# Input projection: who reads the results, sums, and splits the weights; and rows loaded ahead of the norm

### What does this kernel compute?

```python
def layer(x, c, w_ada, b_ada, w_in, g_out, w_out, ln1_g, ln1_b, w1, w2, ln2_g, ln2_b, mix_fn):
    mod = (jax.nn.silu(c) @ w_ada + b_ada)[:, None, :]
    sh1, sc1, g1, sh2, sc2, g2 = jnp.split(mod, 6, axis=-1)
    u = layer_norm(x) * (1 + sc1) + sh1
    aq, ak, av, bq, bk, bv, cq, ck, cv, cf = jnp.split(u @ w_in, IN_SPLITS, axis=-1)
...
    o = jnp.concatenate([group_rms(oa), group_rms(ob), group_rms(oc)], axis=-1) * g_out
    x = layer_norm(ALPHA * x + g1 * (o @ w_out)) * ln1_g + ln1_b
    u = layer_norm(x) * (1 + sc2) + sh2
    f = jnp.square(jax.nn.relu(u @ w1)) @ w2
    x = layer_norm(ALPHA * x + g2 * f) * ln2_g + ln2_b
```

### What does the change do?

In the input projection VectorE reads all results from PSUM; ScalarE sums the products and makes the high parts of chunks 2 to 9; GpSimd makes their low parts and the products, now of 22 conditioning tiles in place of 21 (VectorE has 10 in place of 11). The lists of work are put in a new order, and two small TensorE steps of the gates move to later query tiles. The rows that the norm after the MLP adds go to a buffer of their own (`mlp_x`, over the rows' high and low parts) and are loaded in the last step of the MLP block, as are the first three `w_ada` chunks of layer 1, whose others follow through three buffers. The semaphores are cleared with one instruction on a range.

```diff
-ADA_B = 21
+ADA_B = 22
...
+        mlp_x = at("mlp_rows", U0, [P, NTT, D])
+        ada_r = [at(f"w_ada_r{s}", U0 + 36864 + 8192 * s, [P, CW]) for s in range(3)]
...
         def sp_chunks(sp, l, first=0, last=None):
-            for s in range(ADA_PE[l])[first:last]:
-                sp.dma_start(ada_w[s][:], io["w_ada_k"][l, s]).then_inc(ada_ch[min(s, ADA_PE[0])], 16)
+            for n in range(ADA_PE[l])[first:last]:
+                if l == 0:
+                    sp.dma_start(ada_w[n][:], io["w_ada_k"][l, n]).then_inc(ada_ch[n], 16)
+                else:
+                    if n >= 3:
+                        sp.wait_ge(ada_mm, sum(ADA_PE[:l]) + n - 2)
+                    sp.dma_start(ada_r[n % 3][:], io["w_ada_k"][l, n]).then_inc(ada_ch[n % 3], 16)
...
-        def mlp_rows_loaded(sp, l, first, last):
+        def mlp_rows_loaded(sp, first, last):
 
             for t in range(first, last):
-                sp.dma_start(x_all[0:rows_of(t), t, :], scr_x1[t * P:t * P + rows_of(t), :]).then_inc(row_x[t], 16)
+                sp.dma_start(mlp_x[0:rows_of(t), t, :], scr_x1[t * P:t * P + rows_of(t), :]).then_inc(row_x[t], 16)
...
-                        mlp_rows_loaded(sp, l, 0, 2)
                         second_norm(sp, l - 1)
-                        mlp_rows_loaded(sp, l, 2, NTT)
-                        sp_chunks(sp, l, 0, 2)
                         begin_sp(sp, l)
-                        sp_chunks(sp, l, 2)
-                        chain_stores(sp, 0, lambda t: x_rows(l, t), 0, NTT)
+                        for t in range(NTT):
+                            if t + 3 < ADA_PE[l]:
+                                sp_chunks(sp, l, t + 3, t + 4)
+                            chain_stores(sp, 0, lambda t: x_rows(l, t), t, t + 1)
...
+                    def low_parts(n):
+
+                        c, w = width(n), n % 2
+                        pool.wait_ge(pool_step, 2 * n + 1)
+                        pool.tensor_tensor(w_lo[w][:, 0:c], raw[w][:, 0:c], w_hi[w][:, 0:c].bitcast(F32), ALU.subtract)\
+                            .then_inc(pool_step, 1)
+                        pool.wait_ge(pool_step, 2 * n + 2)
+                        pool.sem_inc(w_ready, 1)
+                        pool.sem_inc(raw_free, 1)
+
                     def products(first, last):
 
                         for i in range(first, last):
...
                         pool.wait_ge(b_c, 32)
                     pool.wait_ge(t_lo, KT + 1)
                     products(0, 2)
+                    done = 2
                     for n in range(2, IN_CH):
-                        pool_weights(pool, n, 1)
+                        low_parts(n)
                         if n < 8:
-                            products(4 * n - 6, min(4 * n - 2, ADA_B))
+                            products(done, done + (4, 4, 3, 4, 4, 1)[n - 2])
+                            done += (4, 4, 3, 4, 4, 1)[n - 2]
...
+                    def high_part(n):
+
+                        c, w = width(n), n % 2
+                        act.wait_ge(raw_in[w], (n - w) * 8 + 16)
+                        act.wait_ge(w_used, n + 1)
+                        act.wait_ge(pool_step, 2 * n)
+                        act.activation(w_hi[w][:, 0:c], raw[w][:, 0:c], ACT.Copy).then_inc(pool_step, 1)
+
                     load_tile(0)
                     load_tile(1)
                     read_turned_rows(act, 0, 8, 0)
-
-                    def read(n, m, done, dst, scale):
-                        act.wait_ge(b_mm, done)
-                        if m == 1:
-                            act.sem_inc(w_used, 1)
-                        act.activation(dst, lin[m], ACT.Copy, scale=scale).then_inc(b_ev, 1)
-
-                    def tile(i):
-                        return qk[:, i, :].rearrange("p (b c) -> p b c", c=NB)
-
...
+                    sums(0, 2)
+                    high_part(2)
+                    sums(2, 8)
+                    high_part(3)
+                    sums(8, 16)
+                    high_part(4)
+                    sums(16, 23)
+                    high_part(5)
+                    sums(23, 30)
+                    high_part(6)
+                    sums(30, 38)
+                    high_part(7)
+                    act.wait_ge(b_gdve, 5)
+                    act.activation(g_e[:], g_u[:], ACT.Exp, scale=-1.0).then_inc(b_gact, 1)
+                    sums(38, 42)
+                    act.wait_ge(b_gdve, 8)
+                    act.activation(g_l[:], g_u[:], ACT.Ln).then_inc(b_gact, 1)
+                    act.wait_ge(b_gact, 2)
+                    act.activation(g_u[:], g_l[:], ACT.Exp, scale=-1.0).then_inc(b_gact, 1)
+                    sums(42, 2 * ADA_B)
+                    high_part(8)
+                    high_part(9)
...
+                    def read(m, done, dst, scale):
+
+                        dve.wait_ge(b_mm, done)
+                        if m == 1:
+                            dve.sem_inc(w_used, 1)
+                        if scale is None:
+                            dve.tensor_copy(dst, lin[m]).then_inc(b_ev, 1)
+                        else:
+                            dve.tensor_scalar(dst, lin[m], scale, None, ALU.mult).then_inc(b_ev, 1)
+
+                    def keys(i):
+                        read(i % 2, i + 1, tile(Q_TILES + i), None)
+
+                    def query(q):
+                        read(q % 2, V_EV + q + 1, tile(q), QSCALE)
+
                     own = Own(dve, b_dve)
                     dve.wait_ge(b_rld, 16)
                     own.did(dve.tensor_tensor_scan(r_y[:, ::-1], one[:].broadcast_to([CROWS, P]), r_x[:, ::-1], 0.0,
                                                    ALU.mult, ALU.add))
-                    conditions(cond, plan_v[0:2], c_rows, ada_junk_v[:])
+                    keys(0)
+                    keys(1)
+                    if l > 0:
+                        dve.wait_ge(b_c, 32)
+                    conditions(cond, plan_v[0:1], c_rows, ada_junk_v[:])
+                    keys(2)
                     dve.wait_ge(b_small, 1)
                     own.did(dve.tensor_copy(r_o[:, P - 1:P], psum[0:CROWS, 7, 0:1]))
                     own.settle()
                     own.did(dve.tensor_scalar(r_o[:, 0:P - 1], r_y[:, 1:P], r_o[:, P - 1:P], None, ALU.add))
-
-                    conditions(cond, plan_v[2:5], c_rows, ada_junk_v[:])
+                    conditions(cond, plan_v[1:2], c_rows, ada_junk_v[:])
+                    keys(3)
+                    conditions(cond, plan_v[2:3], c_rows, ada_junk_v[:])
+                    keys(4)
+                    conditions(cond, plan_v[3:4], c_rows, ada_junk_v[:])
+                    keys(5)
+                    conditions(cond, plan_v[4:5], c_rows, ada_junk_v[:])
+
                     dve.wait_ge(b_rout, 16)
-                    for t in range(NTT):
+                    for j in range(NTT * V_CH):
+                        n, t = j // NTT, j % NTT
+                        dve.wait_ge(b_mm, K_EV + j + 1)
+                        if t == NTT - 1:
+                            dve.sem_inc(w_used, 1)
+                        dve.tensor_copy(v_tok[0:rows_of(t), t, n * VC:(n + 1) * VC], psum[0:rows_of(t), j % 6, 0:VC])\
+                            .then_inc(b_ev, 1)
+                        t, half = j // 3, j % 3 - 1
                         r = rows_of(t)
-                        if t >= 1:
+                        if half == 0 and t >= 1:
                             dve.wait_ge(b_kout, stores_to(t))
-                        for half in range(2):
+                        if half >= 0:
                             dve.wait_ge(b_kt, 2 * t + half + 1)
                             dve.tensor_copy(k_st[0:r, 384 * half:384 * half + 384], psum[0:r, 6 + half, 0:384])\
                                 .then_inc(b_kev, 1)
-                        if t < 6:
-                            conditions(cond, plan_v[t + 5:t + 6], c_rows, ada_junk_v[:])
+                        if half == 1 and t in (0, 2, 4, 6, 7):
+                            i = 5 + (0, 2, 4, 6, 7).index(t)
+                            conditions(cond, plan_v[i:i + 1], c_rows, ada_junk_v[:])
                     cond.settle()
                     add_bias(cond, l, 16 + ADA_B, 48, mods, None)
...
+                    query(0)
                     dve.wait_ge(b_gact, 1)
                     own.did(dve.tensor_scalar(g_u[:], g_e[:], 1.0, None, ALU.add))
                     own.settle()
                     own.did(dve.tensor_scalar(g_l[:], g_u[:], -1.0, None, ALU.add))
                     own.settle()
                     own.did(dve.tensor_tensor(g_e[:], g_e[:], g_l[:], ALU.subtract))
+                    query(1)
+                    dve.wait_ge(b_sum, 2 * ADA_B)
+                    query(2)
                     dve.wait_ge(b_gact, 3)
                     own.did(dve.tensor_tensor(g_e[:], g_e[:], g_u[:], ALU.mult))
                     own.settle()
                     own.did(dve.tensor_tensor(g_e[:], g_e[:], g_l[:], ALU.add))
```

(76 more changed lines are left out.)

### What did one profiled run look like?

One profiled execution on the slowest core, in us unless ns is written; L12 is line 12 of the kernel. 1 busy time (PEld: TensorE's weight loads), 2 busy tenths in 40 slices (PEclk: granted clock), 3 DMA queues, 4 the chain that ended last, 5 costly groups with the idle time before them and its releaser, 6 DMA issues. The chain is left out here.

```text
span 3316.1 us, 47501 instructions
## 1 busy us (share of the span) xinstructions
PE 2945.9 (89%) x18646; PEld 2809.0 (85%) x18646; DVE 1611.6 (49%) x3403; ACT 882.9 (27%) x1768; POOL 1525.3 (46%) x692
## 2 busy tenths in 40 slices
PE   6888899869799999999688888997779999999992
PEld 6887889656799999999688787895659999999992
DVE  6352498556533333333473416884665333333346
ACT  1332366424300110001153315663252110011001
POOL 2675388124344343443237835961243434434334
PEclk6998999889899999999669999998889999999995
DMA  6342111223111111110533412113311111111103
GB/s 244 127 148 75 62 45 49 88 81 128 53 51 38 51 49 39 51 38 25 214 122 126 156 39 76 43 42 108 132 60 57 51 38 51 39 50 51 38 13 117
DMA packets 117547, 254.18 MB, mean 77 GB/s; under 512 B 42628, under 2 KB 79016, under 8 KB 103892
## 3 DMA queue, kind: packets, MB, share of 16 engines
q1 hardware_dynamic: 111348, 230.15, 20.1%
q10 hardware_dynamic: 6048, 22.02, 2.0%
HBM read 217.45 MB, written 42.45 MB: 78 GB/s over the span
## 5 line engine op out<-in xcount | busy, mean ns | idle before, releaser
L375 PE MATMUL psum<-u_hi,w_hi 128*128 128x352 f32 x2016 | 655.8, 325 | 39.3 <-POOLq L358 39.3
L375 PE MATMUL psum<-u_lo,w_hi 128*128 128x352 f32 x2016 | 655.5, 325 | 0.0
L375 PE MATMUL psum<-u_hi,w_lo 128*128 128x352 f32 x2016 | 654.8, 325 | 0.0
L2071 DVE SCALAR_TENSOR_TENSOR acc_t<-psum,mods,acc_t 128x704 f32<-128x704 f32 x720 | 376.1, 577 | 274.4 <-PE psum L375 274.4
L375 PE MATMUL psum<-h_hi,w_lo 128*128 128x352 f32 x1536 | 495.3, 322 | 0.0
L375 PE MATMUL psum<-h_lo,w_hi 128*128 128x352 f32 x1536 | 495.0, 322 | 0.0
L375 PE MATMUL psum<-h_hi,w_hi 128*128 128x352 f32 x1536 | 494.3, 322 | 0.0
L354 POOL CAST w_hi<-w_raw 128x2048 fp32r<-128x2048 f32 (+1 forms) x88 | 170.1, 1933 | 653.5 <-DVEq L2064 356.7
L356 POOL TENSOR_TENSOR w_lo<-w_raw,w_hi 128x2048 fp32r<-128x2048 f32 (+1 forms) x88 | 434.3, 4935 | 7.1
L2054 DVE TENSOR_TENSOR h_relu<-h_relu 128x1056 f32<-128x1056 f32 x64 | 113.1, 1767 | 634.2 <-ACT h_relu L2044 634.2
L375 PEld LDWEIGHTS psum<-u_hi,w_hi 128*128 128x128 f32 x2016 | 383.0, 190 | 41.4 <-POOLq L358 41.1
(11 more groups left out here) (257 smaller groups left out, 5623.1 us busy)
## 6 DMA issues: line engine op xcount, KB each, us to landing
w_raw<-in_w_all SPq DMA_DIRECT2D x86, 1024.0 KB, 4.8
w_ada_b<-in_w_ada_t ACTq DMA_DIRECT2D x42, 512.0 KB, 3.6
w_ada<-in_w_ada_k SPq DMA_DIRECT2D x13, 1024.0 KB, 18.1
w_ada_v<-in_w_ada_t SPq DMA_DIRECT2D x22, 512.0 KB, 3.3
row_tiles<-in_x_prompt SPq DMA_DIRECT2D x16, 512.0 KB, 7.4
scr_o<-o_head SPq DMA_DIRECT2D x32, 256.0 KB, 2.6
row_tiles<-scr_o SPq DMA_DIRECT2D x16, 512.0 KB, 7.1
x_between_norms<-row_tiles SPq DMA_DIRECT2D x16, 512.0 KB, 2.6
```

Of the source, the lines that this page charges most:

```text
L375: mm = pe.matmul(out[:, b, :], w[s][:, c:c + P], a[:, k, b * NB:(b + 1) * NB], start=(k == 0 and w is w_hi and a is a_hi), stop=(k == n - ...
L2071: ins = dve.scalar_tensor_tensor(a, y, mods[:, 40 + m, c:c + 1], a, ALU.mult, ALU.add)
```

### What were the times without the change?

| what | value |
|---|---|
| median time | 3314.0 us (3313.53 to 3315.84) |
| profiled execution, its time | 3317.91 us |
| its span | 3316.1 us |
| TensorE matmuls busy | 2945.9 us (89%) |
| VectorE, ScalarE, GpSimd busy | 1611.6, 882.9, 1525.3 us |
| granted clock, 160 to 320 us, four stretches of 40 us (projection, layer 0) | 0.84, 0.95, 0.91, 0.87 |
| granted clock, 1740 to 1940 us, five stretches of 40 us (projection, layer 1) | 0.96, 0.91, 0.96, 0.96, 0.85 |
| 320 to 360 us: clock, TensorE busy, matmuls | 1.00, 40.00 us, 251 |

### What was expected?

TensorE was taken to pace the input projection, waiting for GpSimd's split chunks; gains of 60 + 12 + 10 + 8 + 3 = 93 us, less a few for new VectorE waits, gave 3225 us, between 3195 and 3263.

### Did it help?

Faster: a run takes 2.7% less time than it did.

The time fell from 3314.1 to 3222.1 us (medians of 4 runs each; 3220.97 to 3232.94 us after); the ratio is 0.9729, with a 95% interval of 0.9708 to 0.975. The profiled execution after took 3232.94 us, with a span of 3231.1 us. It is the slowest of its four: the attention of layer 0 took 229.4 us in it, against 218.6 us before, with a granted clock of 0.79 in one stretch of 40 us in which TensorE was busy for 37.58 us. What sets such a stretch off is not shown. It is not of the change alone: of the seven profiles of this case, two of the experiments' have one too (229.4 us in layer 0, and 229.9 us in layer 1 against 218.5 us before), and the other four have none. So some 11 us of the span after belong to that execution.

A forecast was written before the change was run, and what follows sets the result against it.

The forecast's parts named there:

- waits for split chunks: Input projection: TensorE's largest waits there, for weight chunks from GpSimd, 39.3 us before key and query, 28.2 us before value chunks.
- 72 us forecast: Input projection, both layers: 60 us of waits gained plus 12 us from a clock nearer to 1.
- 60 us of waits: Input projection: 60 of 67 us of TensorE's waits gained by taking the cast from GpSimd and reads from ScalarE.
- 12 us from a higher clock: Input projection: clock of 0.84 to 0.96 in these stretches should stay nearer to 1, gaining 12 us more.
- GpSimd's cycle of 28 us a chunk: Input projection: GpSimd's products, cast and subtraction take 28 us a chunk, against TensorE's 23 us for 144 matmuls.
- first remedy: Input projection: moving the 2.11 us cast off GpSimd cuts its cycle from 28 us to 26 us at most.
- the sums on top of it: Input projection: TensorE also waited 47 us for sums held behind ScalarE's PSUM reads; moved reads let sums come promptly.
- The clears: Semaphore clearing between blocks: one range clear instead of over a hundred saves about 4 of 11 us, twice, 8 us.
- Rows and chunks loaded ahead: Between layers and last norm: loading during the last MLP block saves some 10 us, the last norm's rows about 3 us.
- The other side: VectorE's 41 reads a layer in one queue could each hold TensorE 2.5 us: 205 us lost, near 3425 us; slower 0.06.
- new waits: On VectorE: a few us taken off the 93 us sum of gains.

### Why was the prediction right where it was, and where it missed?

**The main cause.** The kernel fell from 3314.1 to 3222.1 us; 61.9 of these 92.0 us are the input projection, since with the whole projection put back as it was, and the rest of the change kept, it took 3284.0 us. In the projection the cause is that ScalarE's sums no longer stand behind its reads of TensorE's results. Making the sums wait for the same TensorE tiles as before, with the reads left on VectorE and no engine given any work, made the two projections 54.1 us longer and took the kernel from 3221.1 to 3279.7 us. Before, GpSimd waited 47.7 us for sums in layer 0's projection, and six weight chunks a layer were split (cast to a high part, subtracted for the low part) too late for TensorE; with the reads gone from ScalarE it waits 2.0 us with the casts on GpSimd, and 10.2 us with them on ScalarE. Some 15 of the 69 us between the projections with the old and the new work are not brought back by holding the sums; whether they belong to the moved reads or to the new lists of work was not tried.

**What limits the projection.** The prediction said that TensorE waits there for split chunks, 39.3 and 28.2 us over both layers, and that this waiting is what can be gained. That held: the waits for split chunks are gone, and the two projections together became 70.1 us shorter, for 72 us forecast.

**How the 72 us divide.** It counted 60 us of waits and 12 us from a higher clock. The waits fell by 52.8 us net: all 67.5 us went, but 14.7 us of new ones came, 10.5 us for VectorE's copies of turned keys and 4.2 us for its reads of values. The matmuls themselves became 17.3 us shorter, at a mean granted clock of 0.96 and 0.97 where it had been 0.92 and 0.93. Such a mean, below the full 2.4 GHz, means that parts of the stretch ran at the lower level of 1.2 GHz. Before, one such part follows a wait of 4.7 us for a split chunk: from 231.0 to 234.7 us the granted clock was 0.54 and matmuls started 0.21 us apart, then it was 1.00 and they started 0.12 us apart. That fewer waits are the whole reason for the higher mean is not shown. The two errors, 7 us too much and 5 us too little, nearly cancel, and that is luck.

**Why the waits go.** Here a step failed. The prediction took GpSimd's cycle of 28 us a chunk against TensorE's 23 us as the first limit, with the cast leaving GpSimd as the first remedy and the sums on top of it. With the casts put back on GpSimd, and all else as after the change, the kernel took 3221.1 us against 3222.1 us: the cast's move is worth nothing in this change. With the cast moved alone and the reads left on ScalarE it took 3259.0 us, 25.0 us less than with the old projection. The two remedies do not add, because the cast only counted while it stood at the end of a held chain. By the prediction's own figures the 26 us that were left would still have been longer than 23 us, so the gain of 60 us did not follow from the comparison. The comparison took a key or query chunk for all: the three value chunks of layer 0 take 242.1 - 151.5 = 90.6 us after the change, 30 us each. There GpSimd catches up even with the casts: with them put back it ended the splits of these three chunks and of the next one at 151.2, 180.9, 207.2 and 235.5 us, and TensorE waited 1.7 us for the first of them and for no other.

**The clears.** One range clear in place of one clear for each semaphore was put at 4 us, twice. It is worth more: TensorE's wait there fell from 22.0 to 7.0 us, 7.5 us each time, and clearing one by one again cost 12.8 us. The term was right in kind and too small by some 5 to 7 us.

**Rows and chunks loaded ahead.** The prediction gave them 10 us between the layers and 3 us at the end. From the first row turned back to the next turned rows the stretch between the layers fell from 96.7 to 85.2 us, 11.5 us, and the last norm from its first row to the end from 66.4 to 61.8 us, 4.6 us. VectorE no longer waits for the rows between the layers (13.2 us before, with the barrier), and its waits for the turned tiles fell from 12.9 to 3.9 us. That these stood behind a conditioning chunk that was not loaded fits TensorE's wait for one in that block, which is gone after the change:

```profile
PE psum L588 <- DMA w_ada<-in_w_ada_k: 15.7, 1, 15.7
```

TensorE ends its work there 66.1 us after the first row, where it took 85.4 us, but its wait at the end of that block rose from 9.7 to 17.5 us: the norm of the last rows on VectorE and ScalarE sets the end, before as after. The loading ahead was not put back alone. All of the change outside the projection is worth 30.3 us; less 12.8 us for the clears that leaves 17.5 us, beside 16.1 us by the two stretches.

**The other side.** The way to a slower kernel was that VectorE's reads, queued with its other work, hold up TensorE, 205 us in the worst case. Of that 14.7 us came true in the projection, and 2.9 us ahead of the attention, where TensorE's wait for VectorE rose from 17.7 to 20.6 us, and is 17.7 us with the old projection put back. The forecast had taken off 4 us for new waits (93 to 89 us), so this term was too small.

**The sum.** By stretches of the two profiles, 70.1 us for the projections, 13.1 for the stages that hold the clears (6.0 and 7.1), 11.5 between the layers, 4.6 at the end, less 2.9 ahead of the attention, make 96.4 us. The spans of the profiled executions lie 85.0 us apart; without the slow stretch of attention in the one after, 10.8 us, that is 95.8 us. The profiled execution before was 3.8 us above its median, and the medians differ by 92.0 us, for 89 us forecast (3225 us): a close total from terms of which the waits were too large and the clock and the clears too small, and with the wrong share given to the cast.

### What carries over to other kernels?

An engine that is idle most of the time can still set the pace: ScalarE was busy for 27% of the span, and its queue's order held GpSimd, and through it TensorE. Where a wait is put down to one engine's late work, look at what that engine waited for before its work is made less: moving 16 us of casts a layer off GpSimd was worth nothing once its waiting for sums, 47.7 us in layer 0, was gone. And two remedies for one chain are to be priced together, since the second may act only as long as the first is missing.

### What did the runs show of the hardware that was not expected?

Reads of PSUM took VectorE a fifth and a tenth longer than ScalarE: 1258 ns for a tile of 128x1056 against 1050 ns, and 423 ns for 128x258 against 387 ns. GpSimd's product of 128x1024 took 2738 ns with VectorE reading and 2634 ns with the old projection, where the casts were on GpSimd both times. The reads seem to be only a part of this difference: with VectorE reading and the sums held, it took 2681 ns.

Clearing semaphores one by one held TensorE for 11 us at each place, and one instruction for the whole range for 3.3 to 3.7 us, barriers included.
